# Rotary turns and norm broadcasts without a float32 product, and half of the values' projection behind the first scores

## What was changed

Four things are changed. (1) Norm broadcasts use TensorE's transpose in place of a product with the identity, in all three places. (2) In window attention the rotation product is gone: VectorE multiplies the four quarters of 32 partitions by the sines, reading each from the partitions of its partner, with the signs in the table. (3) In latent attention the rotation product of the queries is gone: each head's weights are laid out 128 columns wide, with the 32 rotary columns repeated in swapped order, so that the query product brings the partner channels as rows 96 to 127; the high and low halves of these weights are made in three pieces. (4) The second group of the values' product, and its eviction, stand behind the scores of the attention's second unit.

```diff
+    def copies(self, W, B):
+        if not self.turned:
+            return [(self.of(W), self.of(B))]
+        w = W[:, :, :].rearrange("p a b -> p (a b)")[:, 0:self.kt * 512].rearrange("p (a b) -> p a b", b=128)
+        b = self.of(B).rearrange("p k (h c) -> p (k h) c", c=96)
+        return [(w[:, :, 0:96], b), (w[:, :, 96:112], b[:, :, 80:96]), (w[:, :, 112:128], b[:, :, 64:80])]
...
-                    t = pe.matmul(P("norm", N)[:, c * 128:(c + 1) * 128], RS[:, rs[N], c:c + 1].to_broadcast([128, 128]), cm("ident"),
-                                  start=True, stop=True)
+                    t = pe.transpose(P("norm", N)[:, c * 128:(c + 1) * 128], RS[:, rs[N], c:c + 1].to_broadcast([128, 128]), cm("ident"))
...
-                            h, lo = wh[:, k, i * 96:(i + 1) * 96], wl[:, k, i * 96:(i + 1) * 96]
+                            h, lo = wh[:, k, i * 128:(i + 1) * 128], wl[:, k, i * 128:(i + 1) * 128]
...
-                        for i in (2 * p, 2 * p + 1):
-                            D = rope((half, i), ("rt", l, half, i))
-                            pe.wait_ge(*at("qbc", l, half, i))
-                            pe.matmul(D[0:96, 0:512], cm("rotB")[0:96, :], QB[0:96, i, 0:512], start=True, stop=True).then_inc(*done("rot", l, half, i))
-                    for g in range(2):
+
+                    def values_of(g):
                         D = slot(("vb", l, half, g), ("vb", l, half, g))
...
-                    attend(att[f"b{l}{half}"])
+
+                    def last_values():
+                        yield
+                        values_of(1)
+                    values_of(0)
+                    attend(att[f"b{l}{half}"], last_values())
...
-                    pe.matmul(D[:, 0:512], cm("rotA"), SA[sa[src]][:, 0:512], start=True, stop=True).then_inc(*done("rot", l, *key))
...
-                for i, _ in enumerate(linear(f"kq{l}", hx(NT), lambda j: nt if 0 < j < 5 else NT,
-                                             lambda j: [("kar", l) if j == 0 else ("tokc", f"va{l}") if j == 5 else ("qar", l, j - 1)], pace=4)):
-                    if i % 2 and i > 1:
-                        turn_tile(i // 2 - 1)
+                drain(linear(f"kq{l}", hx(NT), lambda j: nt if 0 < j < 5 else NT,
+                             lambda j: [("kar", l) if j == 0 else ("tokc", f"va{l}") if j == 5 else ("qar", l, j - 1)]))
...
-                act.activation(b.of(WH[homes[s][0]]), b.of(WB[b.n % NW]), ACT.Copy).then_inc(*done("wh", s))
+                for hi, w in b.copies(WH[homes[s][0]], WB[b.n % NW]):
+                    t = act.activation(hi, w, ACT.Copy)
+                t.then_inc(*done("wh", s))
...
-                dve.tensor_tensor(b.of(WL[i]), b.of(WB[b.n % NW]), b.of(WH[i]).bitcast(F32), ALU.subtract).then_inc(*done("wl", s))
+                for (lo, w), (hi, _) in zip(b.copies(WL[i], WB[b.n % NW]), b.copies(WH[i], WB[b.n % NW])):
+                    t = dve.tensor_tensor(lo, w, hi.bitcast(F32), ALU.subtract)
+                t.then_inc(*done("wl", s))
...
+                    def turned_sines(i):
+                        key = (l, half, i)
+                        dve.wait_ge(*at("up", "q", *key))
+                        D = taken(("rope", *key), ("qr", *key))
+                        dve.tensor_tensor(D[64:96, 0:512], P("qb", *key)[96:128, 0:512], RPb[96:128, 1, :], ALU.mult).then_inc(*done("rt", *key))
+
+                    def add_cosines(i):
+                        key = (l, half, i)
+                        x = QB[64:96, i, 0:512]
+                        dve.wait_ge(*at("qbc", *key))
+                        dve.tensor_tensor(x, x, RPb[64:96, 0, :], ALU.mult).then_inc(*done("rc", *key))
+                        dve.wait_ge(*at("rc", *key))
+                        dve.tensor_tensor(x, x, SD[sd["rope", *key]][64:96, 0:512], ALU.add).then_inc(*done("qr", *key))
                     begin(f"wqb{l}", half)
                     begin(f"wkvb{l}", half)
                     if half:
                         los(phases[run[0]][0] + 4)
-                    for p in range(2):
-                        for i in (2 * p, 2 * p + 1):
-                            rope_b((half, i), QB[0:96, i, 0:512], ("qbc", l, half, i), ("qr", l, half, i))
+                    turned_sines(0)
+                    for i in range(4):
+                        if i < 3:
+                            turned_sines(i + 1)
+                        add_cosines(i)
...
+                def rope_quarters(key, x, raw, out):
+
+                    dve.wait_ge(*at("rpa", l))
+                    dve.wait_ge(*at(*raw))
+                    D = taken(("rope", *key), out)
+                    for p in range(0, 128, 32):
+                        q = p + 32 if p % 64 == 0 else p - 32
+                        t = dve.tensor_tensor(D[p:p + 32, 0:512], x[q:q + 32, :], RPa[q:q + 32, 1, :], ALU.mult)
+                    t.then_inc(*done("rt", *key))
+                    dve.wait_ge(*at("rt", *key))
+                    dve.tensor_tensor(x, x, RPa[:, 0, :], ALU.mult).then_inc(*done("rc", *key))
+                    dve.wait_ge(*at("rc", *key))
+                    dve.tensor_tensor(x, x, D[:, 0:512], ALU.add).then_inc(*done(*out))
```

More of the change, by code:

```diff
@@ L112 @@
     flat: bool = False
+    turned: bool = False
     ring: str = ""
@@ L123, in of, with heads @@
         return W[:, 0:self.kt, 0:self.cols]
+    def copies(self, W, B):
[4 more added lines that the diff above has]
+        return [(w[:, :, 0:96], b), (w[:, :, 96:112], b[:, :, 80:96]), (w[:, :, 112:128], b[:, :, 64:80])]
+    def heads(self, W):
+        return W[:, :, :].rearrange("p a b -> p (a b)")[:, 0:self.kt * 512].rearrange("p (a b) -> p a b", b=512)
 @dataclass
@@ L209, in const_arrays @@
     add("upto", (p[:, None] <= p[None, :]).astype(np.float32))
[L210 to L213, removed]
     rb = np.zeros((128, 96))
@@ L240, in const_arrays @@
     a, b = angles(64), angles(32)
-    rope_a = np.stack([np.tile(f(a), (4, 1)) for f in (np.cos, np.sin)], axis=1).astype(np.float32)
-    rope_b = np.stack([np.tile(f(b), (2, 1)) for f in (np.cos, np.sin)], axis=1).astype(np.float32)
+    rope_a = np.stack([np.tile(np.cos(a), (4, 1)), np.tile(np.concatenate([np.sin(a), -np.sin(a)]), (2, 1))], axis=1).astype(np.float32)
+    rope_b = np.stack([np.tile(np.cos(b), (4, 1)), np.concatenate([np.sin(b), np.sin(b), -np.sin(b), np.sin(b)])], axis=1).astype(np.float32)
     return dict(cmain=main, cbf=low, csel=sel, crope_a=rope_a, crope_b=rope_b)
@@ L340, in weight_blocks @@
             add(Block(f"wqb{l}", half, 3, 384, True, lambda W, wqb=wqb: [
-                (flat(W)[:, 0:1152].rearrange("p (a b) -> p a b", b=384), wqb)], ("up", "q", l, half, 3), True))
+                (flat(W)[:, 0:1152].rearrange("p (a b) -> p a b", b=384), wqb)], ("up", "q", l, half, 3), True, True))
             add(Block(f"wkvb{l}", half, 4, 256, True, lambda W, wkv=wkv, half=half: [
@@ L499, in build @@
                 QB, KB, VB = sb("QB", 96, 4, NT, scope=sm), sb("KB", 96, 4, NT, scope=sm), sb("VB", 128, 6, 256, scope=sm)
-                RPb = sb("RPb", 96, 2, NX, scope=sm)
+                RPb = sb("RPb", 128, 2, NX, scope=sm)
                 with ExitStack() as sk:
@@ L1545, in tensor_program @@
                     b = of[f"wqb{l}"][half]
-                    wh, wl = (b.of(w) for w in whole(b))
+                    wh, wl = (b.heads(w) for w in whole(b))
                     for i in range(4):
-                        D = slot(("qb", l, half, i), ("qbc", l, half, i))
+                        D = slot(("qb", l, half, i), ("qbc", l, half, i), ("rt", l, half, i))
                         if (half, i) == (0, 1):
@@ L1553, in tensor_program @@
                                 pe.wait_ge(*at("qll", l, k))
-                            h, lo = wh[:, k, i * 96:(i + 1) * 96], wl[:, k, i * 96:(i + 1) * 96]
+                            h, lo = wh[:, k, i * 128:(i + 1) * 128], wl[:, k, i * 128:(i + 1) * 128]
                             for o, c in cols_of(nt):
-                                pe.matmul(D[0:96, o:o + c], h, QLh[:, k, o:o + c], start=k == 0, stop=False)
-                                pe.matmul(D[0:96, o:o + c], h, QLl[:, k, o:o + c], start=False, stop=False)
+                                pe.matmul(D[:, o:o + c], h, QLh[:, k, o:o + c], start=k == 0, stop=False)
+                                pe.matmul(D[:, o:o + c], h, QLl[:, k, o:o + c], start=False, stop=False)
                             for o, c in cols_of(nt):
-                                t = pe.matmul(D[0:96, o:o + c], lo, QLh[:, k, o:o + c], start=False, stop=k == 2)
+                                t = pe.matmul(D[:, o:o + c], lo, QLh[:, k, o:o + c], start=False, stop=k == 2)
                         t.then_inc(*done("up", "q", l, half, i))
@@ L1652, in tensor_program @@
             for j in range(8):
-                t = pe.matmul(D[:, j * 128:(j + 1) * 128], GM[:, 1, 1, j, 0:1].to_broadcast([128, 128]), cm("ident"), start=True, stop=True)
```

(16 more changed lines are left out.)

## The computation

```python
def rms_norm_2(x, g):
    xf = x.astype(jnp.float32)
    y = xf * lax.rsqrt(jnp.mean(xf * xf, axis=-1, keepdims=True) + EPS)
    return (y * g.astype(jnp.float32)).astype(x.dtype)

def apply_rope(x, cos, sin):
    xf = x.astype(jnp.float32)
    x1, x2 = jnp.split(xf, 2, axis=-1)
    ...
    return jnp.concatenate([x1 * c - x2 * s, x2 * c + x1 * s], axis=-1).astype(x.dtype)

def mla_project(q_lat, kv_lat, g_qa, w_qb, g_kva, w_kvb):
    B, T = q_lat.shape[:2]
    q = (rms_norm_2(q_lat, g_qa) @ w_qb).reshape(B, T, H_B, NOPE_B + ROPE_B)
    kv = (rms_norm_2(kv_lat, g_kva) @ w_kvb).reshape(B, T, H_B, NOPE_B + V_B)
    return q[..., :NOPE_B], q[..., NOPE_B:], kv[..., :NOPE_B], kv[..., NOPE_B:]
...
    qa = apply_rope(qa_x.reshape(B, S, H_A, HD_A), cos_a, sin_a)
    ka = apply_rope(ka_x.reshape(B, S, HKV_A, HD_A), cos_a, sin_a)
    ...
    qn_x, qr_x, kn_x, vb_x = mla_project(qlb_x, kvlb_x, g_qa, w_qb, g_kva, w_kvb)
    qr_x = apply_rope(qr_x, cos_b, sin_b)
```

## Baseline

| | |
|---|---|
| median of 3 runs | 2468.96 us (2465.03 to 2470.64) |
| profiled execution, its time | 2467.05 us |
| its span in the trace | 2465.2 us |
| mean granted TensorE clock | 0.989 |
| PE (TensorE matmul) busy | 2370.0 us, 96% |
| DVE (VectorE) busy | 1545.7 us, 63% |
| ACT (ScalarE) busy | 1028.4 us, 42% |
| POOL (GpSimd) busy | 533.7 us, 22% |
| chain that ended last, by engine | PE 83%, DVE 9%, ACT 4%, issue 3%, POOL 1% |

### One profiled run, no edit

How to read it: one execution, slowest core, us unless ns; L and a number is a source line. 1 busy time by engine, 2 the same in 40 slices (tenths; PEclk the granted TensorE clock), 3 DMA queues, 4 the chain that set the end, 5 groups by cost and what they waited for, 6 DMA issues and landing times.

```text
span 2465.2 us, 37427 instructions
## 1 busy us (share of the span) xinstructions
PE 2370.0 (96%) x14791; PEld 1986.9 (81%) x14791; DVE 1545.7 (63%) x2602; ACT 1028.4 (42%) x1955; POOL 533.7 (22%) x380
## 2 busy tenths in 40 slices
PE   8988999999999999999999999999999999999998
PEld 6765767777788887679977899998876688889898
DVE  4757545553434336677467867975656786788774
ACT  3337542532222235563246433334435543654343
POOL 3005212320210212231014211023623200322021
PEclk9998999999999999999999999999999999999999
DMA  5231152354532311002300122223120024013332
GB/s 193 71 104 52 36 188 69 120 160 147 168 107 88 130 50 39 27 1 69 103 26 2 43 78 60 61 78 136 50 58 29 26 69 120 10 44 114 101 110 88
DMA packets 197168, 198.72 MB, mean 81 GB/s; under 512 B 15832, under 2 KB 189624, under 8 KB 196866
## 3 DMA queue, kind: packets, MB, share of 16 engines
q1 hardware_dynamic: 191106, 178.23, 23.4%
q10 hardware_dynamic: 5888, 18.09, 2.0%
HBM read 186.87 MB, written 9.44 MB: 80 GB/s over the span
## 4 chain that ended last, share of the span: by engine, by line
PE 83%; DVE 9%; ACT 4%; issue 3%; POOL 1%; SPq 0%; DMA 0%; ACTq 0%; DVEq 0%; POOLq 0%
PE PS L941 9%; PE PS L942 9%; PE PS L944 9%; PE PS L895 6%; PE PS L897 6%; PE PS L896 6%; PE PS L1063 5%; PE PS L1093 4%; PE PS L868 4%; PE PS L871 4%; PE PS L869 4%; PE PS L1077 3%; DVE WL L2447 1%; PE PS L1135 1%; DVE ST L2603 1%
## 5 line engine op out<-in xcount | busy, mean ns | idle before, releaser
L2447 DVE TENSOR_TENSOR WL<-WB,WH 128x2048 fp32r<-128x2048 f32 (+3 forms) x86 | 185.8, 2160 | 208.6 <-ACT WH L1692 199.2
L941 PE MATMUL PS<-HH,WH 128*128 128x512 f32 (+4 forms) x768 | 298.1, 388 | 4.4 <-DVE XTb L3019 1.5
L942 PE MATMUL PS<-HL,WH 128*128 128x512 f32 (+4 forms) x768 | 284.9, 377 | 0.0
L944 PE MATMUL PS<-HH,WL 128*128 128x512 f32 (+4 forms) x768 | 271.4, 377 | 0.0
L3576 POOL TENSOR_SCALAR SA<-SA,ST 128x768 f32<-128x768 f32 (+4 forms) x80 | 143.7, 1796 | 512.8 <-DVE ST L2615 512.8
L1708 ACT ACTIVATE WH<-WB 128x512 fp32r<-128x512 f32 x240 | 141.9, 624 | 148.5 <-DVE WB L2459 111.8
L1692 ACT ACTIVATE WH<-WB 128x2048 fp32r<-128x2048 f32 (+3 forms) x86 | 148.0, 1721 | 131.9 <-PE PS L944 67.4
L2472 DVE TENSOR_TENSOR WL<-WB,WH 128x512 fp32r<-128x512 f32 x240 | 182.6, 775 | 32.1 <-ACT WH L1708 32.0
L895 PE MATMUL PS<-SH,WH 128*128 128x384 f32 (+1 forms) x576 | 180.6, 314 | 1.2 <-DVE WB L2506 1.2
L941 PEld LDWEIGHTS PS<-HH,WH 128*128 128x128 f32 (+2 forms) x768 | 141.6, 184 | 48.4 <-issue 8.9
L897 PE MATMUL PS<-SH,WL 128*128 128x384 f32 (+1 forms) x576 | 180.0, 313 | 0.0
(11 more groups left out here) (461 smaller groups left out, 6056.3 us busy)
## 6 DMA issues: line engine op xcount, KB each, us to landing
WB<-in_w_in_dram SPq DMA_DIRECT2D x61, 1024.0 KB, 5.3
WB<-in_w_ff_dram SPq DMA_DIRECT2D x32, 1024.0 KB, 5.5
WB<-in_w_mod_dram SPq DMA_DIRECT2D x24, 1024.0 KB, 5.3
WB<-in_w_branch_dram SPq DMA_DIRECT2D x24, 512.0 KB, 3.4
WB<-in_w_o_dram SPq DMA_DIRECT2D x8, 1024.0 KB, 5.4
WB<-in_w_in_dram SPq DMA_DIRECT2D x14, 512.0 KB, 6.5
WB<-in_cmp_w_dram SPq DMA_DIRECT2D x4, 1024.0 KB, 5.6
WB<-in_w_mkv_dram SPq DMA_DIRECT2D x4, 1024.0 KB, 5.1
```

The source lines that it names most:

```text
L941: pe.matmul(D[0:m, d + o:d + o + w], h, xh[:, o:o + w], start=first, stop=False)
L942: pe.matmul(D[0:m, d + o:d + o + w], h, xl[:, o:o + w], start=False, stop=False)
L944: t = pe.matmul(D[0:m, d + o:d + o + w], lo, xh[:, o:o + w], start=False, stop=last)
L2447: dve.tensor_tensor(b.of(WL[i]), b.of(WB[b.n % NW]), b.of(WH[i]).bitcast(F32), ALU.subtract).then_inc(*done("wl", s))
```

## On the chip

New time over old: 1.0021, so close to no change.

The changed kernel takes 2472.40 us (median of 20 runs, 2469.75 to 2478.71) against 2468.53 us (20 runs, 2461.45 to 2472.88): ratio 1.0021, 95% interval 1.0013 to 1.0029. By the ratio it is slower by about 5 us (the two medians lie 3.9 us apart), where 24 us less were forecast. The profiled execution has a span of 2468.5 us.

The account below looks back on a forecast made before the run. The prediction took TensorE, busy 96% of the span, as the bound, with VectorE becoming the limit in latent attention. Gains of 10 + 10 + 4 = 24 us off 2469 gave 2445 us, range 2434 to 2457.

Parts of the forecast that it names:

- broadcasts: Norm factors, all three places: transposes replace float32 products at half the time, about 84 come off, roughly 10 us.
- window attention's rotations: Before window attention: ten rotation products, 10.2 us, leave TensorE between projection tiles that never wait; about 10 to 11 us.
- latent attention: Latent groups: sixteen products, 15.0 us, go and half the values move; nominally 20 us or more, but 4 us counted.
- VectorE's extra passes hide in window attention: Window attention: three more VectorE passes per tile, 20 us in all, should hide, since VectorE idled 4.51 us before the last rotation.
- VectorE's chain alone sets the first maximum of a latent group: Latent groups: twelve rotation passes in a row behind a low half become the limit; first maximum only about 1 us earlier per group.
- The split weight copies: Latent groups: the low half and its high half come in three pieces, perhaps 1 us longer together.
- The values behind the scores: Latent attention: half of the values, some 2.2 us for each of four groups, moves into the wait for the first exponentials.
- The way it could end slower: VectorE's 20 us of passes land before both window attentions, split copies delay latent projections: about 2476 us; slower given 0.03.

## Looking back

### Why the prediction was wrong

The forecast was 2445 us and faster; the change made the kernel slower by 0.21% (interval 0.13% to 0.29%), 2472.4 us.

The forecast was a sum of three gains. Set against what the timed runs give for each part (all on the scale of the kernel before, each known to about 3 us):

```
part                          forecast us   measured us
broadcasts                        -10           -8
window attention's rotations      -10           +5
latent attention                   -4           +7
sum                               -24           +5
```

The broadcasts were measured alone; the window's +5 is what putting its rotations back took off; the latent +7 is what then remains above the broadcasts alone. The trace of one execution has the same sum of +13 us for the last two, but divides it 8 and 5, so which of them lost more is not settled. Two steps of the forecast failed: that VectorE's extra passes hide in window attention, and that VectorE's chain alone sets the first maximum of a latent group.

**The main cause.** In each latent group the buffer in PSUM that holds head 0's queries is taken again by the keys' product. With the rotation folded into the query product, VectorE must read that buffer too before it is free, and VectorE's program put this read behind the low halves of the next weights, which become possible only when the last query product is done. TensorE stood still four times, 19.7 us in all (longest 5.3 us), and ran part of the keys' products behind each wait at a granted clock of 0.50. With only the order of VectorE changed, the sine passes of two heads ahead of those low halves, the kernel took 2458.23 us, 0.51% or 12.6 us less than the changed kernel on the same scale. That is more than the whole slowdown, and more than the 7 us that the latent part had cost: with the wait gone, the part also shows the gain that it holds.

**The second cause.** With window attention's rotations alone put back on TensorE the kernel took 2465.00 us, 0.22% or 5.4 us less. Both repairs together took 2452.80 us, 0.78% less, about the sum, so these are two losses. The window's is the larger miss against the forecast: about 15 us, where the latent part missed by about 11 us.

Point by point:

- *The broadcasts, roughly 10 us off.* Right in mechanism and near in size. By themselves they made the kernel 0.31% faster, 8 us (2458.14 against 2466.18 us). A broadcast fell from 0.30 to 0.17 us, which for 84 of them is 11 us, and most of it reached the end. The Trainium skill's page "Perfetto Trace Analysis", section "Transposes", asks for the transpose in place of a standard matmul wherever a transpose is meant; the trace agrees, 10.9 us in place of 19.2 for 64 of them, although here the goal was a broadcast and the transpose a means.

- *The window attention's rotations, 10 to 11 us off because VectorE's passes hide in its idle time.* This step failed. The idle time was read at one place, 4.51 us ahead of the last rotation of layer 0, and carried over to both layers. The sizes were right: three more passes of 0.68 us a tile, 20 us in all (measured 27.3 us for the 40 quarter passes, where ten whole passes took 6.9). From the first tile's copy to the first maximum VectorE had been idle for 21.8 us in layer 0 and for 11.7 us in layer 1, and the extra passes of the five tiles take 10.4 us in each: half of the idle time in layer 0, nearly all of it in layer 1. Layer 0 has room: its first maximum came 2.5 us sooner (45.34 us behind the first tile's copy in place of 47.87), and this gain was gone at the end of the attention; the granted clock over the 30 us behind the first maximum was 0.84, where it had been 1.00. Layer 1 has queries of 512 tokens in place of 768, so TensorE is done with a tile in 5.5 us in place of 8.3, while the rotation passes, over 512 tokens in both, are as long. There VectorE went from 78% to 95% busy over the last 29 us, the first maximum came 4.4 us later (39.98 in place of 35.54), and TensorE's saved time came back as an 8.3 us wait.

- *In the latent groups VectorE becomes the limit and the first maximum comes about 1 us sooner per group.* The chain of VectorE's work was the right place to look, but the sum left out what frees the PSUM buffer. It took for granted that the keys' product still starts where it did, right behind the queries. Its start moved behind a VectorE pass, and the four first maxima came 3.9 us later in all (58.7 us in place of 54.8), not 4 us sooner. With the order mended they came 9.5 us sooner (45.3), more than twice what was forecast: two of the twelve passes do fit into VectorE's idle time ahead of the low halves, which the prediction, holding all twelve to run in a row behind a low half, did not see. In time, the latent part so mended is worth 0.26% or about 6 us against the broadcasts alone (both repairs, ratio 0.9943 against 0.9969), near the 4 us forecast, but in another order than the one predicted. Of it 3 to 4 us came from the values, and only about 3 us, which is no more than the uncertainty, from taking 15.0 us of rotation products off TensorE.

- *The split weight copies, perhaps 1 us longer together.* Right: ScalarE's copy went from 1.16 to 1.65 us and VectorE's from 1.36 to 1.90 us. In the changed kernel both stand ahead of the sine pass, so about 1 us of each 5 us wait is theirs, an estimate from these durations. They were still split when the change of order alone gave back 12.6 us.

- *The values behind the scores.* A gain of 3 to 4 us, though it could not show: with the other two faults mended, taking this move back gave 2455.95 us against 2452.80 us (five runs each, all of the one above all of the other, though the intervals of the ratios overlap), and TensorE's waits for the exponentials rose from 5.5 to 9.7 us.

- *The way it could end slower, 2476 us from extra passes ahead of both window attentions and late latent projections.* Near the measured time, but the mechanism was right only for layer 1 and the chance given to it was 3%.

**How much was the clock.** Behind each of the four long waits in the latent groups the granted clock was 0.50 for 2 us and more (942.0 to 944.0 us in the first), that is 1.2 in place of 2.4 GHz: a keys' product of 512 columns was followed by the next after 0.42 us just behind the first wait (942.02 to 942.44), and after 0.22 us before the change (942.55 to 942.77). This agrees with the Trainium skill, page "TensorE: Matmul & The Clock Gate", section "What's actually happening", which names these two levels for an idle and a busy engine. With idle products put into the waits, ahead of the keys' products and of the window attentions' scores, the clock stayed at 1.00 in the latent groups and the four latent groups took 7.2 us less to their first maxima. Yet the kernel, at 2469.09 us, gained only about 3 us on the changed one and was still no faster than before. So the clock is a part of the price of the waits, and the waits, 19.7 us at the keys' products of which the change of order left 2.5, are the main cause. Why the measured 3 us are less than the 7.2 us read from the trace stays open, as does how the loss of 7.4 us over layer 1's window attention divides between the later start (4.4 us) and the clock and the later values behind it; no run separates these.

### What to carry to other kernels

When a pass is moved to another engine, list every buffer that this pass now reads and ask who frees it, and what stands ahead of that read in the new engine's program: the price here was one order of two passes, worth 0.5% of the kernel. Look for idle time at each place where the extra work lands, not at one of them, above all where layers differ in size. A change in several parts should be judged part by part: this one held a gain of 8 us and another of 3 to 4 us, both hidden under the waits that its other parts made.

### What the runs showed of the hardware

- A VectorE pass over 32 partitions of 512 float32 elements takes as long as one over 128 partitions: 683 ns against 693 ns. Cutting a pass into quarters by partition costs the full time of each quarter.
- A transpose whose input is one column broadcast to 128 x 128 spreads that column over the partitions in 0.17 us, against 0.30 us for the float32 product with the identity, with one record in place of two.
- Query weights 128 columns wide cost TensorE no more than 96 wide: the spacing of a 512-column product stayed at 0.23 us, and the extra rows carried the rotation for nothing on TensorE.
